# A decoder trunk on eight cores: the sums moved to VectorE, slice 0 loaded in two parts, new orders

### Which function is being tuned?

```python
h = rms_norm(x, norm_g)                     # x: (1, 512, 1024) float32
z = h @ w_in                                # splits: aq ak av ag bq bkv bbg bg cu cg mg
ya = (rms(diff_attention(qa, ka, va, lam)) * silu(ag)) @ w_branch[0]      # 4 heads, two softmax maps each
yb = (nsa_attention(qb, k_cmp, v_cmp, k_slc, v_slc, k_win, v_win) * silu(bg)) @ w_branch[1]
yc = (pool_mixer(cu) * silu(cg)) @ w_branch[2]      # trailing means over 2, 4, 8, 16
g = sigmoid(mg)                                     # 3 x 1024 channels
out = x + (g[0] * ya + g[1] * yb + g[2] * yc) @ w_out
```

### Which lines change?

The x half and the weight half of slice 0 come in two transfers. ScalarE begins with `x 0`. The products of slice 0 are issued as four high by high ones, which wait for the two high halves, and then the eight with a low half. VectorE takes over `ssum` (pairs of squares added two at a time), `ownh` and `sso`; `osum` on TensorE does the last addition of `sso` by accumulation. The masks of the scores are made in a step `masks` of their own, later than `consts`. The A heads are transposed like the others, and `ptd` adds the two maps by a reduction out of PSUM and then scales. The orders of `STREAM` and of all engines are new (cut here to their beginnings).

```diff
-STREAM = """ag.0 bq.0 bq.1 aq.0 cmp.0 bg.0 ag.1 aq.1 ak.0 bg.1 cg.0 cg.1 ph.0 ak.1 mg0.0 mg0.1 mg0.2 mg0.3 ph.1 mg1.0 mg1.1 mg1.2 ph.2 mg1.3
-    ph.3 cu.0 mg2.0 cu.1 mg2.1 mg2.2 mg2.3 xt.0 xt.1 wb2.0 wb2.1 av.0 av.1 wb0.0 wb1.0 wb1.1 wb0.1 wo.0 wo.1 wo.2 wo.3""".split()
+STREAM = """bq.0 aq.0 bq.1 cmp.0 ag.0 ag.1 aq.1 bg.0 bg.1 ak.0 cg.0 cg.1 ak.1 ph.0 mg0.0 mg0.1 mg0.2 mg0.3 ph.1 ph.2 ph.3 mg1.0 mg1.1 cu.0
+    mg1.2 mg2.0 mg1.3 cu.1 mg2.1 mg2.2 xt.0 mg2.3 av.0 xt.1 wb2.0 wb2.1 wo.0 wb0.0 av.1 wb1.0 wb1.1 wb0.1 wo.1 wo.2 wo.3""".split()
...
 PE_ORDER = """
-    kv sw 0, kv sw 1, kv sw 2, kv sw 3, kv sw 4, bbg, kv sw 5, own bq.0, osum, own bq.1, sums, kv sw 6, kv sw 7, rrow, own ag.0,
-    qtr bq, own ag.1, ktr sw 0, cmp 0, ktr sw 1, cmp 1, ktr sw 2, own aq.0, own bg.0, ktr sw 3, own aq.1, cmp 2, cmp 3, sc 4, own cg.0,
...
+    kv sw 0, kv sw 1, kv sw 2, kv sw 3, kv sw 4, kv sw 5, own bq.0, osum, bbg, own bq.1, sums, kv sw 6, kv sw 7, rrow, own ag.0,
+    qtr bq, own ag.1, own aq.0, ktr sw 0, cmp 0, ktr sw 1, cmp 1, own aq.1, own bg.0, ktr sw 2, cmp 2, ktr sw 3, cmp 3, own cg.0, sc 4,
...
 ACT_ORDER = """
-    split sw 0, ssq 0, ssq 1, x 0, split sw 1, split sw 2, x 1, x 2, ssq 2, split sw 3, x 3, ssq 3, x 4, ssq 4, split sw 4,
-    split sw 5, x 5, ssq 5, ssq 6, x 6, split sw 6, split sw 7, x 7, sso, ssq 7, consts, qs bq, drain bbg, split cmp 0, kd sw 0,
...
+    x 0, split sw 0, x 1, ssq 0, split sw 1, ssq 1, ssq 2, x 2, ssq 3, x 3, split sw 2, split sw 3, x 4, x 5, split sw 4, ssq 4, ssq 5,
+    x 6, x 7, ssq 6, split sw 5, ssq 7, split sw 6, split sw 7, sso, drain bbg, consts, qs bq, split cmp 0, kd sw 0, kd sw 1,
...
 DVE_ORDER = """
-    split sw 0, x 0, x 1, split sw 1, x 2, split sw 2, x 3, x 4, split sw 3, split sw 4, split sw 5, x 5, x 6, consts, split sw 6,
-    osum, x 7, split sw 7, sums, qs bq, ks sw 0, rdiag, split cmp 0, qn bq, ks sw 1, gates, kn sw 0, ks sw 2, ks sw 3, qtd bq,
...
+    split sw 0, x 0, x 1, split sw 1, x 2, x 3, split sw 2, x 4, ssum 0, x 5, split sw 3, split sw 4, ssum 1, consts, split sw 5,
+    split sw 6, split sw 7, ownh, sso, x 6, x 7, ssum 2, osum, sums, qs bq, gates, qn bq, rdiag, split cmp 0, ks sw 0, kn sw 0,
+    ks sw 1, ks sw 2, split cmp 1, qtd bq, kn sw 1, ks sw 3, kn sw 2, ktd sw 0, split cmp 2, ktd sw 1, masks, split cmp 3, kn sw 3,
...
 POOL_ORDER = """
-    ssum 0, ssum 1, ssum 2, ssum 3, ownh, ssum 4, ssum 5, sso, ssum 6, ssum 7, osum, sums, qs bq, ks sw 0, ks sw 1, ks sw 2, ks sw 3,
-    qs aq, xb 1, xpad, ks ak 0, ks ak 1, ptc, ks ak 2, ks ak 3, phi2, oas
+    xpad, osum, sums, qs bq, ks sw 0, ks sw 1, ks sw 2, ks sw 3, qs aq, xb 1, ks ak 0, ptc, ks ak 1, ks ak 2, ks ak 3, phi2, oas
...
@@ -448,7 +446,9 @@
                     dst = ring[:, 5 + (a - 4) // 2, :]
                 sp.dma_start(dst, xw_in[:, a * 2 * SEQ:b * 2 * SEQ]).then_inc(xw_loaded[i], 16)
 
-            for i in range(len(PARTS)):
+            sp.dma_start(xw[:, 0, 0:SEQ], xw_in[:, 0:SEQ]).then_inc(x0_loaded, 16)
+            sp.dma_start(xw[:, 0, SEQ:2 * SEQ], xw_in[:, SEQ:2 * SEQ]).then_inc(xw_loaded[0], 16)
+            for i in range(1, len(PARTS)):
                 xw_part(i)
             sp.dma_start(misc[:, :], misc_in).then_inc(misc_done, 16)
...
-                if kind == "ownh":
-                    pool.wait_ge(c_in, 16)
-                    pool.wait_ge(misc_done, 16)
-                    pool.tensor_tensor(ho[:, :, :], xoh[:, :, :], bc(gcol, [P, NK, QH]), ALU.mult).then_inc(ho_done, 1)
-                elif kind == "ssum":
-                    pool.wait_ge(sqx_done, a + 1)
-                    if a == 0:
-                        ins = pool.tensor_copy(rall[:, :], sqx[:, 0, :])
-                    else:
-                        pool.wait_ge(ssum_done, a)
-                        ins = pool.tensor_tensor(rall[:, :], rall[:, :], sqx[:, a % 4, :], ALU.add)
...
-                elif kind == "sso":
-                    pool.wait_ge(sqo_done, 1)
-                    link(pool.tensor_tensor(sqo[:, 0:4, :], sqo[:, 0:4, :], sqo[:, 4:8, :], ALU.add))
-                    link(pool.tensor_tensor(sqo[:, 0:2, :], sqo[:, 0:2, :], sqo[:, 2:4, :], ALU.add))
-                    pool.tensor_tensor(sso[:, :], sqo[:, 0, :], sqo[:, 1, :], ALU.add)
-                    pool.tensor_tensor(sso2[:, 0:Q], sqo[:, 0, HALO:QH], sqo[:, 1, HALO:QH], ALU.add)
-                    link(pool.tensor_tensor(sso2[:, Q:2 * Q], sqo[:, 0, HALO:QH], sqo[:, 1, HALO:QH], ALU.add))
-                    pool.sem_inc(sso_done, 1)
-                elif kind == "osum":
...
                 if kind == "x":
                     if a == 0:
                         act.wait_ge(c_in, 16)
-                    act.wait_ge(xw_loaded[part(a)], 16)
+                    act.wait_ge(xw_loaded[part(a)] if a else x0_loaded, 16)
                     act.activation(hT_hi[:, a, :], xw_of(a)[:, 0:SEQ], ACT.Copy, scale=gcol[:, a:a + 1]).then_inc(hT_hi_done, 1)
...
                 elif kind == "ssq":
-                    act.wait_ge(xw_loaded[part(a)], 16)
+                    act.wait_ge(xw_loaded[part(a)] if a else x0_loaded, 16)
                     if a >= 4:
-                        act.wait_ge(ssum_done, a - 3)
-                    act.activation(sqx[:, a % 4, :], xw_of(a)[:, 0:SEQ], ACT.Square).then_inc(sqx_done, 1)
+                        act.wait_ge(ssum_done, (a - 4) // 2 + 1)
+                    act.activation(sqx[:, a if a < 4 else 2 + a % 2, :], xw_of(a)[:, 0:SEQ], ACT.Square).then_inc(sqx_done, 1)
...
+                elif kind == "masks":
+                    dve.wait_ge(c_in, 16)
+                    dve.wait_ge(pool_consts, 1)
+                    lo_ = slice(Q, 2 * Q)
+                    dve.tensor_copy(identb[:, :], ident[:, :])
+                    dve.tensor_scalar(mask[:, :], iota_k[:, :], qp, NEG, ALU.is_gt, ALU.mult)
+                    dve.tensor_scalar(K2[lo_, :, :], iota_k[lo_, :].unsqueeze(1).broadcast_to([Q, 4, SEQ]), qp[lo_, :], NEG, ALU.is_gt,
+                                      ALU.mult).then_inc(dve_consts, 1)
+                elif kind == "ssum":
+                    dve.wait_ge(sqx_done, 4 + 2 * a)
+                    link(dve.tensor_tensor(sqx[:, 0:2, :], sqx[:, 0:2, :], sqx[:, 2:4, :], ALU.add))
+                    if a == 2:
+                        link(dve.tensor_tensor(rall[:, :], sqx[:, 0, :], sqx[:, 1, :], ALU.add))
+                    dve.sem_inc(ssum_done, 1)
+                elif kind == "ownh":
+                    dve.wait_ge(c_in, 16)
+                    dve.wait_ge(misc_done, 16)
+                    dve.tensor_tensor(ho[:, :, :], xoh[:, :, :], bc(gcol, [P, NK, QH]), ALU.mult).then_inc(ho_done, 1)
+                elif kind == "sso":
+                    dve.wait_ge(sqo_done, 1)
+                    link(dve.tensor_tensor(sqo[:, 0:4, :], sqo[:, 0:4, :], sqo[:, 4:8, :], ALU.add))
+                    link(dve.tensor_tensor(sqo[:, 0:2, :], sqo[:, 0:2, :], sqo[:, 2:4, :], ALU.add))
+                    dve.sem_inc(sso_done, 1)
-                    dve.tensor_copy(identb[:, :], ident[:, :])
-                    dve.tensor_copy(fold[0:Q, :], ident[0:Q, 0:Q])
-                    dve.tensor_copy(fold[Q:2 * Q, :], ident[Q:2 * Q, Q:2 * Q])
-                    dve.tensor_scalar(mask[:, :], iota_k[:, :], qp, NEG, ALU.is_gt, ALU.mult)
-                    dve.tensor_scalar(K2[lo_, :, :], iota_k[lo_, :].unsqueeze(1).broadcast_to([Q, 4, SEQ]), qp[lo_, :], NEG, ALU.is_gt, ALU.mult)
...
@@ -953,7 +951,10 @@
                 elif kind == "ptd":
                     wait_tr_made(dve, ("pt", a))
                     dve.wait_ge(rt_done, 1)
-                    free_tr(dve.tensor_tensor(WT[:, :, a, :], tr_bank[:, 0:NT * Q].rearrange("p (k q) -> p k q", k=NT), bc(rt, [P, NT, Q]), ALU.mult))
+                    w, m = WT[:, :, a, :], tr_bank.rearrange("p (k m q) -> p k q m", k=NT, m=2)
+                    free_tr(dve.reduce_sum(w, m, AX.X))
+                    wait_tr_drained(dve, ("pt", a))
+                    dve.tensor_tensor(w, w, bc(rt, [P, NT, Q]), ALU.mult).then_inc(wt_done, 1)
...
                 elif kind == "osum":
                     pe.wait_ge(sso_done, 1)
                     wait_tr_free(pe, step)
-                    pe.matmul(tr_bank[:, 0:2], sso2[:, :], ones[:, 0:2], start=True, stop=True)
-                    pe.matmul(tr_bank[0:QH, 2:4], sso[:, :], ones[:, 0:2], start=True, stop=True).then_inc(tr_made, 1)
+                    for i in range(2):
+                        for m in range(2):
+                            pe.matmul(tr_bank[rows_(m), 0:2], sqo[:, i, HALO:QH], ones[:, 0:2], start=i == 0, stop=i == 1)
+                    for i in range(2):
+                        ins = pe.matmul(tr_bank[0:QH, 2:4], sqo[:, i, :], ones[:, 0:2], start=i == 0, stop=i == 1)
+                    ins.then_inc(tr_made, 1)
                 elif kind == "sums":
-                    pe.wait_ge(ssum_done, NK)
+                    pe.wait_ge(ssum_done, 3)
...
@@ -1164,10 +1169,24 @@
```

(93 more changed lines are left out.)

### What does the profiler show before the change?

How to read it: one execution, slowest core, us unless ns; L and a number is a source line. 1 busy time by engine, 2 the same in 40 slices (tenths; PEclk the granted TensorE clock), 3 DMA queues, 4 the chain that set the end, 5 groups by cost and what they waited for, 6 DMA issues and landing times.

```text
span 216.4 us, 3576 instructions; the slowest of 8 cores (212.7 to 216.4 us)
## 1 busy us (share of the span) xinstructions
PE 193.4 (89%) x1126; PEld 127.9 (59%) x1126; DVE 87.8 (41%) x165; ACT 69.4 (32%) x152; POOL 43.5 (20%) x61
## 2 busy tenths in 40 slices
PE   7269999989999999999999579999999999959494
PEld 7147876846758686675755344454464687713272
DVE  0187894467625667713424454144430001022301
ACT  2393640287122346451217713311420008000000
POOL 5151765657004000500003740100000000010000
PEclk9857999999999999999999999999999999988999
DMA  5999999526979961993599971799999999997001
GB/s 145 250 317 325 349 341 313 195 88 180 270 262 265 318 259 29 318 295 139 194 273 274 307 315 48 214 295 298 339 333 335 348 332 347 330 329 270 0 3 49
DMA packets 8402, 53.50 MB, mean 247 GB/s; under 512 B 1088, under 2 KB 1472, under 8 KB 2368
## 3 DMA queue, kind: packets, MB, share of 16 engines
q1 hardware_dynamic: 7648, 52.33, 75.0%
q10 hardware_dynamic: 736, 0.94, 1.6%
HBM read 53.01 MB, written 0.26 MB: 246 GB/s over the span
## 4 chain that ended last, share of the span: by engine, by line
PE 73%; DMA 14%; DVE 5%; issue 4%; ACT 2%; DVEq 1%; SPq 0%; ACTq 0%
PE PS L1118 10%; DMA ring<-wst 10%; PE PS L1122 9%; PE PS L1123 8%; PE PS L1124 8%; PE PS L1270 7%; PE PS L1072 6%; PE PS L1086 4%; DMA xw_sb<-xw 4%; PE PS L1130 3%; PE PS L1252 2%; PE PS L1101 2%; PE PS L1077 2%; PE PS L1284 2%; PE PS L1112 2%
## 5 line engine op out<-in xcount | busy, mean ns | idle before, releaser
L1122 PE MATMUL PS<-kv_hi,hT_hi 128*128 128x512 f32 x64 | 27.3, 427 | 6.2 <-DVE hT_lo L795 6.2
L1123 PE MATMUL PS<-kv_lo,hT_hi 128*128 128x512 f32 x64 | 26.4, 413 | 0.0
L1124 PE MATMUL PS<-kv_hi,hT_lo 128*128 128x512 f32 x64 | 26.2, 410 | 0.0
L507 POOL TENSOR_SCALAR st<-st 128x4 f32<-128x4 f32 (+3 forms) x12 | 4.4, 366 | 105.7 <-DVE st L961 49.6
L1118 PE MATMUL PS<-ring,ho 128*64 128x512 f32 x96 | 23.0, 602 | 0.0
L1072 PE MATMUL PS<-ring,ho 128*64 128x256 f32 x160 | 19.0, 384 | 0.0
L1122 PEld LDWEIGHTS PS<-kv_hi,hT_hi 128*128 128x128 f32 x64 | 12.7, 198 | 9.6 <-issue 6.8
L942 DVE TENSOR_REDUCE st<-PS 128x1 f32<-128x512 f32 x12 | 8.3, 692 | 21.8 <-PE PS L1220 13.2
L710 ACT ACTIVATE Pr<-PS,st 128x512 f32<-128x512 f32 x12 | 8.2, 686 | 26.9 <-DVE st L942 25.1
L508 POOL TENSOR_TENSOR st<-st,half_pow 128x4 f32<-128x4 f32 (+3 forms) x12 | 15.4, 1284 | 1.8
L1072 PEld LDWEIGHTS PS<-ring,ho 128*64 128x64 f32 x160 | 10.8, 136 | 7.0 <-issue 2.4
(11 more groups left out here) (232 smaller groups left out, 300.6 us busy)
## 6 DMA issues: line engine op xcount, KB each, us to landing
ring<-wst SPq DMA_DIRECT2D x40, 1024.0 KB, 13.0
home_h<-wst SPq DMA_DIRECT2D x3, 1024.0 KB, 16.6
xw_sb<-xw SPq DMA_DIRECT2D x4, 512.0 KB, 9.0
ring<-xw SPq DMA_DIRECT2D x2, 1024.0 KB, 15.6
home_kv<-wst SPq DMA_DIRECT2D x2, 1024.0 KB, 25.9
misc_sb<-misc SPq DMA_DIRECT2D x1, 800.0 KB, 18.3
late_sb<-late ACTq DMA_DIRECT2D x1, 384.0 KB, 7.5
xr_sb<-xr ACTq DMA_DIRECT2D x1, 256.0 KB, 2.6
```

The costliest lines, as they stand in the source:

```text
L1122: pe.matmul(o, s[0], m[0], start=start, stop=False)
L1123: pe.matmul(o, s[0], m[1], start=False, stop=False)
L1124: return pe.matmul(o, s[1], m[0], start=False, stop=stop)
```

### What were the times without the change?

| | before |
|---|---|
| time, median of 3 runs (lowest to highest), us | 216.87 (216.51 to 217.85) |
| the profiled execution: time; span of the slowest core, us | 217.99; 216.4 |
| spans of the eight cores, us | 212.7 to 216.4 |
| busy in the slowest core: TensorE, VectorE, ScalarE, GpSimd, us | 193.4, 87.8, 69.4, 43.5 |
| VectorE busy from 24 to 32 us of the span | 7.94 |
| start to start of two 128x512 products of the first pass, until 18.8 us and after it, us | 0.43, 0.23 |
| first pass over the eight slices: first product starts, last one ends, us | 12.90, 44.8 |
| read from HBM, MB; mean rate over the span, GB/s | 53.0, 246 |

### Faster or slower?

The edit saved 4.5% of the run time.

| | before | after |
|---|---|---|
| time, median (lowest to highest), us | 217.2 (216.51 to 217.85) | 207.34 (207.24 to 207.57) |
| ratio after to before, 95% interval | | 0.955 (0.951 to 0.958) |
| spans of the eight cores in the profiled execution, us | 212.7 to 216.4 | 203.3 to 205.3 |
| first product of the first pass starts, median of the cores, us | 12.77 | 7.60 |
| first pass and its sums done (`rrow` starts), same | 44.84 | 41.40 |

The kernel became 9.9 us faster; 212.4 had been forecast, with a range from 209.4. In some executions of this program the cores of a die run at a lower granted clock and the time is 15 us or more longer; all times here leave those out, which leaves one or two executions for three of the experiments.

A forecast was written before the change was run, and what follows sets the result against it. TensorE was taken to bound the kernel, busy for 193.4 of 216.4 us. The terms, 216.9 - 3.0 (beginning) - 1.5 (transposes for folding), gave 212.4 us, range 209.4 to 215.6.

The forecast's parts named there:

- The orders I take as even: Whole kernel: the new orders of the engines were given no gain or loss in the sum.
- The orders of the middle: First projections to products with x: covered by the orders taken as even, with no term of their own.
- Slice 0 one slice ahead: Beginning: products from about 7.5 us put TensorE twelve products, 2.8 us, ahead; counted as 3.0 us gained.
- The cap that the prediction feared: Before slices 6 and 7: TensorE waits at bq.1 for weights landing near 32 us, capping gain at about 3 us.
- The sums on VectorE: VectorE's busiest stretch: masks moved off and GpSimd's slow adds gone pay for the sums it takes over; no net term.
- Transposes in place of folding products: Four A heads: 0.59 us of transposes replace 1.07 us of folding, some 1.9 us of TensorE; counted as 1.5 us.
- The rival: Slices 5 to 7: VectorE delivers halves and sums late, TensorE loses its lead; 217.5 us, no separate chance given.

### Why was the prediction wrong?

The kernel went from 217.2 to 207.34 us; forecast were 212.4, in a range from 209.4 to 215.6. The direction was right, over half of the gain was missed, and what was counted sat in the wrong place.

**The step that failed: "The orders I take as even".** The prediction put the new orders of all engines at nothing, without a reason. The main cause of the result is the new order of the last thirty us. Before, TensorE's program put each of three transposes too close behind the product that its operand came from, so TensorE stood still for 2.69, 1.66 and 1.59 us while other engines made the operand, and in five of eight cores its granted clock fell at the first wait, so that the 16 products of one branch's output weights took up to 5.35 instead of 3.60 us. The change moves those weights into the first wait and two other pieces into the others. Put into the kernel before, with nothing else changed, that order alone took it from 217.49 to 211.30 us; taken out of the changed kernel it cost 4.7 us (212.08). With only the first of the transposes put back early the time was 209.46 (one execution), so the first wait with its clock is worth 2.1 and, by difference, the two others 2.6. The three waits stood in the trace of before, where TensorE was busy for 17.2 of the last 26.4 us; the prediction read only where TensorE was busy and not where it wasn't.

**The orders of the middle, taken as even as well.** With the old orders from the first projections to the products with x, and the old stream of weights, the changed kernel took 209.5 to 209.9 us: 2.3 us more (1.4 if it is taken beside the 218.1 us of the kernel before in that session). Ahead of three transposes near 120 us TensorE then waits 1.30, 0.89 and 0.75 us again, where the changed kernel has 0.89 and 0.93 in all, and 0.69 ahead of the row of norms. Behind the waits near 120 us the clock falls in four of eight cores, in the kernel before as with the old middle (0.58 from 122 to 126 us in one of them); in the changed kernel it falls in none.

**Slice 0 one slice ahead, counted as 3.0 us: wrong, though the picture of the start was right.** The first product came at 7.6 us, where about 7.5 was forecast, slice 1 started at 12.5 (12.7 was forecast), and in seven of eight cores the clock stayed at its high level until 21 us. But TensorE then outran the engines that split the slices: in the slowest core it waited 1.31, 0.43 and 1.82 us for low halves of the weights, the last because VectorE had the halves of x 4 and x 5 and a sum in front, and the x halves wait for a transfer that lands at 16.2 us (another order there was not tried). Behind this last wait the clock fell in three cores, 13 products in four us against 19 in a core where it didn't, and the slowest core sets the time. With the old beginning put back the kernel took 207.24 us, no more than the 207.34 of the changed one. The gain is there in the typical core, 1.3 us in the median of all cores' spans (203.65 against 204.95), and gone in the slowest one (205.5 in both). The cap that the prediction feared, TensorE standing at its own projection bq.1 for late weights, never came into play: the step started at 34.4 us without a wait. It was no news of the change either, as it stood before slices 6 and 7, with its weights third in the stream, in the old order too.

**The sums on VectorE, taken as paid for by less contention: right, and without value.** With them given back to GpSimd the kernel took 207.54 us (one execution); with that and the old beginning together 207.05. VectorE's low half beside a GpSimd add took 2.42 us instead of 0.75, yet in the changed kernel the sums between VectorE's own halves make slice 3 wait as much.

**Transposes in place of folding products, counted as 1.5 us: right sign, too large.** With the folding products put back the kernel took 207.84 us, 0.5 more. TensorE does save 1.7 us, near the 1.9 that the prediction worked out from 1.07 us for a head's folding and 0.59 for its transposes, but 0.6 of it comes back as waits, and only 0.5 reaches the time.

**The rival, that VectorE delivers slices 5 to 7 late and the kernel ends at 217.5 us:** VectorE did deliver late, but at slices 1 to 3, by 1.8 us at slice 3; TensorE waited at none of slices 5 to 7. That took most of the beginning's gain and no more.

**What the parts sum to.** Undone one by one in the changed kernel they cost 4.7, 2.3, 0.5, 0.2 and 0 us, 7.7 of 9.9, and only the first two are clear of the about 1 us by which the kernel before differs between sessions. In the typical core the sum nearly closes: 5.3 for the end, 3.1 for the middle, 0.85 for the foldings and 1.25 for beginning and sums together are 10.5, of some 11 us (214.4 to 215.05 before, 203.65 after). There the end is worth the same 5.3 us in both kernels, against 6.2 and 4.7 in the time. So what stays open in the time is mostly in which cores the falls of the clock meet, though that is read from the spans and not tried by itself. With beginning and sums both undone the first pass still ended 2.0 us sooner than in the kernel before (42.85 and 44.84, medians of the cores): 0.95 is there at the first product already, 0.69 the wait ahead of the row of norms that the new order avoids. What the new order of the first pass itself is worth wasn't tried alone.

### What carries over to other kernels?

In an order of fixed steps look first for the waits of the engine that bounds the kernel, each with the chain behind it, and ask which independent work could stand in it; at the end of a kernel nothing later can absorb such a wait, and filling the three of them took 6.2 us off one kernel and 4.7 off the other here. An earlier first instruction is worth only what the feeding engines can keep up with: check the second, third and fourth tile's operands before counting the first one's lead. Where the slowest of eight cores is the metric, read the typical core beside it: a gain that it has can be hidden by one fall of the clock in another. And a change of order in a diff deserves a term of its own in the sum, worked out from the waits that it touches.

### What did the runs show of the hardware?

Behind a wait of TensorE of 2.69 us in the kernel before the granted clock went to its low level in five of eight cores (0.79 mean from 190 to 198 us in each, 1.00 in the other three), and not in the same ones each time; the three that kept it there had lost it near 120 us, behind waits of 1.30 and 0.89 us. In the changed kernel a wait of 1.82 us was followed by it in core 2, one of 1.88 in core 1 and one of 2.24 in core 0 weren't, so the length of the wait alone doesn't tell. The price was 1.7 us in both places (5.35 against 3.65 us for the same 16 products, `rrow` at 43.0 against 41.3), and in all four executions of the changed kernel the slowest core is one with a mean granted clock of 0.991 or 0.992, where others have 1.00. The Trainium skill (TensorE: Matmul & The Clock Gate, HAM oscillation) says that idle gaps in a matmul stream let the clock fall to half and that the next products then run slow; the products 0.43 us apart behind the wait in core 2, 0.23 at the high level, agree.

A fp32 operation of VectorE with two tensor inputs that started at 14.44 us, inside an add of GpSimd from 13.87 to 16.30, ended at 16.86, 0.56 us behind that add's end, where it takes 0.75 us alone. The Trainium skill (SBUF — State Buffer, two separate sides) describes the port pair that both engines use as an exclusive lock that the first comer holds for its whole instruction; the numbers fit that, and not a shared rate. Moving the adds to VectorE, two at a time over 1024 elements in 1.22 us where GpSimd took 2.43, removed the blocking but put the adds into VectorE's own line.
